# A transformer-like layer on eight cores: three w_in column blocks of the next group are loaded ahead of the down-projection, which keeps two of the five weight buffers

## The chip, the cores and the metric

The kernel runs on all 8 cores of one Trainium2 chip. Every core runs the same program on its own share of the tokens, and no core waits for another. The time of a run is the device time of the slowest core in microseconds. The kernel before took 1320.88 us (median of 3 runs, 1319.03 to 1321.81).

## The reference, cut to what matters

One layer with two sub-layers on a residual stream of width 1024. All weights are float32 in device memory and are cast to bf16 on the way in.

```python
h = rms(x, g1) * (1 + scale) + shift
p, q, k, v, gp, gn = split(h @ w_in)          # 512 | 512 | 512 | 512 | 1024 | 1024 columns
na   = attend(rms(q), rms(k), v)              # context: dense; latent: neighbourhood + cached keys
pool = pool_mixer(p)                          # windows 2/4/8/16, per-group linear map
x = x + ga * ((sigmoid(gp) * (pool @ w_pool_proj) + sigmoid(gn) * (na @ w_na_proj)) @ w_o)
h = rms(x, g2) * (1 + scale2) + shift2
u = conv3(h @ w_up)                           # 2 x 2816 columns, width-3 depthwise conv
x = x + gf * ((silu(a) * g) @ w_down)         # a, g = halves of u; w_down is 2816 x 1024
```

Outputs are the new x for prompt and sample tokens, and the prompt's k and v.

## The kernel before, in words

Each core handles three token groups one after the other, in `group(G)`: prompt group 0 (512 tokens), prompt group 1 (512 tokens) and the sample group (640 rows for attention, 512 own tokens). Here they are called P0, P1 and S. The weights don't fit on chip together, so each group streams all of them again.

**The weight ring.** `NRING = 5` buffers `R[0]` to `R[4]` of [128, 8, 512] bf16 (1 MB each) take the weights in the order in which they are used. `unit(loads)` takes the next buffer in rotation (`uidx % NRING`) and issues its load on the GpSimd (POOL) queue. A load waits until the matmuls that read the buffer's previous content are done, and GpSimd issues strictly in program order, so a load that waits holds up all later ones. GpSimd does nothing else here but issue DMAs. The Sync queue (SP) carries the loads of x and the stores of y, k and v.

**Stages of a group, in order.** (1) Units for k, v, q and p (4 loads from w_in). A software pipeline over 128-token chunks: N1 loads and normalizes x, N2 transposes it into `hT`, K1/V1 and Q1 are the projections, K2/K3/Q2/Q3 normalize and transpose k and q. Chunks 0 and 1 of P1 and S are normalized ahead of time, during the previous group's down-projection (`prefetched`). (2) Pooling and attention. (3) The gated merge (6 units) and w_o (2 units). (4) The up-projection with conv and gate: 11 units of w_up, each loaded in two halves, the second of which waits for the first to land. (5) `mod_rows(cond, 1)`: where the conditioning changes (P0 and S, not P1) two units of w_mod give the gate row GF. (6) The down-projection: for each of two column halves j, three units of w_down with 8, 8 and 6 row blocks (1 MB, 1 MB, 0.75 MB), and for each unit 4 token chunks x 8 (or 6) matmuls of 128x512, which accumulate over the three units in four PSUM banks. At the end of each j the four banks are multiplied by GF, added to x, written to one of two `ybuf` tiles and stored; a `ybuf` tile can be written again when its store has landed.

Because the ring is a plain rotation, the last units of a group and the first of the next follow each other in it. In the following table a number is a ring buffer, and in brackets is what it held before:

```
        down 1..6                                            next group's k, v, q, p
P0:     0[up 9] 1[up 10] 2[up 11] 3[mod a] 4[mod b] 0[down 1]      1[down 2] 2[down 3] 3[down 4] 4[down 5]
P1:     4[up 7] 0[up 8] 1[up 9] 2[up 10] 3[up 11] 4[down 1]        0[down 2] 1[down 3] 2[down 4] 3[down 5]
```

Of the kernel before, what the change touches and what calls it, by code (L numbers as in the profile page):

```python
# [16 lines left out]
NRING = 5  # L17
# [124 lines left out]
class Builder:  # L142
# [59 lines left out]
        self.pools[pool][1] = idx + 1  # L202
        return b

    def unit(self, loads):
        s = self.uidx % NRING
        self.uidx += 1
        R = self.R[s]
        for dfn, src in loads:
            self.ld("R%d" % s, dfn(R), src, w=[("R", s)], q="pool")  # L210
        return s
# [4 lines left out]
    def build(self):  # L216
# [100 lines left out]
                xl = self.kf[:, 2 * c:2 * c + 2, :].rearrange("p a c -> p (a c)")  # L317
                self.norm_A(xl, [("kf", 2 * c), ("kf", 2 * c + 1)], 128, c, False)

        self.group(dict(kind="p", g=0, cond=0, prefetch=pf_prompt1))  # L320
        self.group(dict(kind="p", g=1, cond=0, prefetched=True, prefetch=pf_sample))
        self.group(dict(kind="s", cond=1, prefetched=True))
        P.finish_waits("sp")
        P.emit()
        return nc
# [252 lines left out]
    def group(self, G):  # L578
        P = self.P
        kind, cond = G["kind"], G["cond"]  # L580
        win = self.w_in.rearrange("(kc p) c -> p kc c", p=128)
        if kind == "p":
            g = G["g"]
# [17 lines left out]
        G1 = self.G1F[:, cond, :]  # L601
        S1 = self.modF[:, cond, 0:8]
        G2 = self.G2F[:, cond, :]
# [3 lines left out]
        if kind == "s":  # L607
            for cc in range(4):
                self.k_transposes(self.na[:, cc, :], 128, 1152 + cc * 128, ("na", cc), 9 + cc)
        s_k = self.unit([(lambda R: R[:, :, :], win[:, :, 1024:1536])])  # L610
        s_v = self.unit([(lambda R: R[:, :, :], win[:, :, 1536:2048])])
        s_q = self.unit([(lambda R: R[:, :, :], win[:, :, 512:1024])])
        s_p = self.unit([(lambda R: R[:, :, :], win[:, :, 0:512])])
        kctx = {}

# [182 lines left out]
        for i2 in range(11):  # L798
            s = self.unit([(lambda R: R[:, :, 0:256], wup[:, :, i2 * 256:(i2 + 1) * 256]),
                           (lambda R: R[:, :, 256:512], wup[:, :, DFF + i2 * 256: DFF + (i2 + 1) * 256])])  # L800
# [38 lines left out]
        wd = self.w_down.rearrange("(kc p) c -> p kc c", p=128)  # L839
        P.alias(["ybuf0", "ybuf1"], ["pT", "T1", "T2"])  # L840
        yslot = 0
        if G.get("prefetch") is not None:
            G["prefetch"]()
        for j in range(2):
            banks = [self.bank("main") for _ in own]
            for u in range(3):
                nk_ = 8 if u < 2 else 6
                su = self.unit([(lambda R, nk_=nk_: R[:, 0:nk_, :], wd[:, 8 * u:8 * u + nk_, j * 512:(j + 1) * 512])])
                for oi in range(len(own)):
                    b = banks[oi]  # L850
                    for kk in range(nk_):
                        k = 8 * u + kk
                        self.mm(self.ps[b][:, :], self.actT[:, k, oi * 128:(oi + 1) * 128], self.R[su][:, kk, :], k == 0, k == 21,
                                r=[("R", su), ("actT", k)], w=[("ps", b)], inc=(kk == nk_ - 1))
            for oi, xi in enumerate(own):
                b = banks[oi]
                ys = yslot % 2
                yslot += 1
                yb = self.ybuf[:, ys, :]
                self.tt(yb, self.ps[b][:, :], self.GF[:, j * 512:(j + 1) * 512], ALU.mult, r=[("ps", b), "GF"], w=["ybuf%d" % ys])  # L860
                self.tt(yb, yb, self.xres[:, xi, j * 512:(j + 1) * 512], ALU.add, r=["ybuf%d" % ys, ("x", xi)], w=["ybuf%d" % ys])
                if kind == "p":
                    dst = self.yp[G["g"] * 512 + oi * 128: G["g"] * 512 + (oi + 1) * 128, j * 512:(j + 1) * 512]
                else:
                    dst = self.ys[oi * 128:(oi + 1) * 128, j * 512:(j + 1) * 512]
                self.st("yb%d" % ys, dst, yb, r=["ybuf%d" % ys])
# [273 lines left out]
```

How the kernel before makes its waits and increments, by code:

```python
                def body(engine, lst=lst):  # L126
                    for waits, fn, inc in lst:
                        for s, v in waits:
                            engine.wait_ge(self._semof(s), v)
                        if fn is None:
                            continue
                        ins = fn(engine)
                        if inc is not None:
                            if inc[0] == "e":
                                ins.then_inc(self.sem[inc[1]], 1)
                            else:
                                ins.then_inc(self.dsem[inc[1]], 16)
```

## Time and profile before

| | |
|---|---|
| median of 3 runs | 1320.88 us |
| profiled execution, its own time | 1313.06 us |
| its span on the slowest core (core 0) | 1311.5 us |
| spans of the 8 cores | 1282.8 to 1311.5 us |
| busy: TensorE (PE) / VectorE (DVE) / ScalarE (ACT) / GpSimd (POOL) | 903.2 / 687.5 / 468.1 / 136.4 us |
| granted TensorE clock, mean of core 0 | 0.857 of full |
| DMA engines' busy share, mean | 0.69 |

A row of the timeline gives start, duration, engine, line, operation, tiles and count, and in brackets how long the engine was idle before and what ended it. L150 is the matmul helper, L194 the load helper, L197 the store helper, L167 a two-tensor operation of VectorE. "DVE sb_PF" at L167 in a down-projection is the evacuation to `ybuf`, which lies in the tile PF. A DMA's "us to landing" runs from its issue until its data are in place.

### The profile page before, as it was taken

How to read it: one execution, taken by the hardware profiler on the slowest of the kernel's cores; microseconds unless marked ns; L12 is line 12 of the kernel's file. 1: busy time of each engine (PE TensorE's matmuls, PEld its weight loads, DVE VectorE, ACT ScalarE, POOL GpSimd, SP SyncE). 2: the span in 40 equal slices, each digit the busy share in tenths (PEclk: the TensorE clock that was granted, in tenths of full speed). 3: DMA queues.
4: the chain of work that ended last, by engine and by line, in shares of the span. 5: the costliest groups of instructions: out<-in, count | busy, mean ns of one | idle time of the engine just before them, and what ended most of it. 6: DMA issues, size and time to landing. Idle time of an engine off the chain costs nothing.

```text
span 1311.5 us, 17926 instructions; the slowest of 8 cores (1282.8 to 1311.5 us)
## 1 busy us (share of the span) xinstructions
PE 903.2 (69%) x5190; PEld 457.8 (35%) x5244; DVE 687.5 (52%) x1492; ACT 468.1 (36%) x953; POOL 136.4 (10%) x166
## 2 busy tenths in 40 slices
PE   0245586368979465487598884768766987488878
PEld 0122232123424222233243342325444652265533
DVE  3235542156982345633589525655555334588833
ACT  1123431034541033431455403445776212455510
POOL 3000001011211000010121110000001001111010
PEclk9977688578989777688699897879889988699989
DMA  9955507998799956419788998120129248867882
GB/s 156 147 111 85 84 9 101 159 122 108 98 138 185 187 124 107 94 13 117 96 101 110 137 175 171 62 76 14 28 37 138 42 83 113 112 81 98 120 121 81
DMA packets 174831, 135.80 MB, mean 104 GB/s; under 512 B 29193, under 2 KB 167562, under 8 KB 174738
## 3 DMA queue, kind: packets, MB, share of 16 engines
q0 software_dynamic: 150432, 111.25, 62.8%
q1 hardware_dynamic: 24306, 23.42, 6.0%
q8 instruction: 45, 0.74, 0.2%
q14 instruction: 48, 0.39, 0.1%
HBM read 235.41 MB, written 10.49 MB: 187 GB/s over the span
## 4 chain that ended last, share of the span: by engine, by line
PE 34%; DVE 21%; DMA 20%; issue 12%; ACT 10%; DVEq 1%; ACTq 0%; POOL 0%; SPq 0%; POOLq 0%
PE ps L150 34%; DMA sb_ring<-w_in 6%; DVE sb_PF L179 5%; DMA sb_ring<-w_up 4%; DMA sb_ring<-w_o 4%; ACT sb_PF L163 3%; DVE sb_PF L167 3%; DMA yp<-sb_PF 3%; ACT sb_hT L163 3%; DVE sb_hT L175 2%; DMA sb_xres<-xp 2%; DMA sb_ring<-w_mod 2%; ACT sb_ATT L163 2%; DVE sb_sq L167 2%; DVE sb_na L172 2%
## 5 line engine op out<-in xcount | busy, mean ns | idle before, releaser
L150 PE MATMUL ps<-sb_hT,sb_ring 128*128 128x512 bf16 (+3 forms) x2030 | 389.2, 344 | 63.9 <-DMA sb_ring<-w_in 23.6
L150 PEld LDWEIGHTS ps<-sb_hT,sb_ring 128*128 128x128 bf16 x2048 | 200.7, 101 | 240.0 <-issue 110.3
L179 DVE SCALAR_TENSOR_TENSOR sb_PF<-ps,sb_vecF,sb_PF 128x510 f32<-128x510 f32 (+1 forms) x352 | 209.2, 614 | 38.6 <-ACT sb_PF L163 19.3
L150 PE MATMUL ps<-sb_ring,sb_hT 128*128 128x512 bf16 (+1 forms) x372 | 116.0, 474 | 63.3 <-DVE sb_hT L175 45.4
L163 ACT ACTIVATE sb_ATT<-ps 128x320 bf16<-128x320 f32 (+3 forms) x275 | 108.9, 447 | 119.7 <-PE ps L150 65.8
L163 ACT ACTIVATE sb_PF<-ps,sb_vecF 128x512 f32<-128x512 f32 (+1 forms) x176 | 108.5, 660 | 27.2 <-PE ps L150 27.1
L150 PE MATMUL ps<-sb_ring,sb_ATT 128*128 128x512 bf16 x516 | 116.9, 387 | 0.8 <-issue 0.3
L163 ACT ACTIVATE sb_sq<-ps 128x512 f32<-128x512 f32 (+2 forms) x95 | 51.2, 539 | 146.8 <-PE ps L150 127.2
L150 PE MATMUL ps<-sb_Vaug,sb_ATT 128*128 128x65 bf16 x656 | 58.9, 204 | 61.4 <-DVE sb_ATT L167 26.4
L167 DVE TENSOR_TENSOR sb_sq<-ps,sb_sq 128x512 f32<-128x512 f32 (+1 forms) x64 | 37.9, 592 | 118.7 <-ACT sb_sq L163 97.3
L194 POOL DMA_DIRECT2D sb_ring<-w_up x66 | 57.7, 878 | 341.2 <-DMA sb_ring<-w_up 297.4
L163 ACT ACTIVATE sb_PF<-sb_PF 128x512 f32<-128x512 f32 (+1 forms) x88 | 46.1, 524 | 119.8 <-DVE sb_PF L179 119.7
L150 PEld LDWEIGHTS ps<-sb_ring,sb_hT 128*128 128x128 bf16 (+1 forms) x384 | 43.5, 118 | 124.9 <-issue 102.7
L153 PE MATMUL ps<-sb_identB,sb_xh 128*128 128x128 bf16 (+1 forms) x248 | 25.2, 241 | 79.4 <-DVE sb_hT L175 40.7
L150 PEld LDWEIGHTS ps<-sb_Vaug,sb_ATT 128*128 128x128 bf16 x656 | 41.9, 101 | 97.2 <-issue 85.9
L163 ACT ACTIVATE sb_hT<-ps,sb_modF,sb_G1F 128x128 bf16<-128x128 bf16 x68 | 31.0, 456 | 124.6 <-PE ps L153 68.4
L150 PEld LDWEIGHTS ps<-sb_ring,sb_ATT 128*128 128x128 bf16 x528 | 52.3, 99 | 65.9 <-issue 6.2
L150 PE MATMUL ps<-sb_ATT 128*128 128x320 bf16 (+1 forms) x240 | 72.8, 335 | 0.8 <-ACT sb_PF L163 0.8
L167 DVE TENSOR_TENSOR sb_PF<-ps,sb_GF 128x512 f32<-128x512 f32 x24 | 16.5, 689 | 92.2 <-PE ps L150 55.4
L163 ACT ACTIVATE sb_xh<-sb_xres 128x1024 bf16<-128x1024 f32 (+1 forms) x22 | 23.1, 1051 | 115.8 <-DVE sb_xres L167 74.0
L150 PE MATMUL ps<-sb_ring,sb_mergedT 128*128 128x512 bf16 (+1 forms) x218 | 58.4, 428 | 8.2 <-DMA sb_ring<-w_o 6.9
L167 DVE TENSOR_TENSOR sb_ATT<-sb_PF 128x512 bf16<-128x512 f32 (+1 forms) x88 | 49.2, 559 | 10.7 <-ACT sb_PF L163 1.8
(91 smaller groups left out, 892.1 us busy)
## 6 DMA issues: line engine op xcount, KB each, us to landing
sb_ring<-w_up POOLq DMA_DIRECT2D x66, 512.0 KB, 7.7
sb_ring<-w_in POOLq DMA_DIRECT2D x24, 1024.0 KB, 21.7
sb_ring<-w_mod POOLq DMA_DIRECT2D x16, 1024.0 KB, 18.4
sb_ring<-w_down POOLq DMA_DIRECT2D x12, 1024.0 KB, 20.6
sb_ring<-w_o POOLq DMA_DIRECT2D x6, 1024.0 KB, 21.3
sb_xres<-xp SPq DMA_DIRECT2D x10, 512.0 KB, 9.4
sb_ring<-w_down POOLq DMA_DIRECT2D x6, 768.0 KB, 22.6
sb_kf<-xs SPq DMA_DIRECT2D x9, 512.0 KB, 4.5
```

The source lines that it names most:

```text
L150: e.matmul(o, lhsT=l, rhs=rr, start=s, stop=t, skip_group_check=sk), r=r, w=w, inc=inc)
L153: self.P.op("pe", lambda e, o=out, i=in_, d=ident: e.transpose(o, i, d), r=r, w=w)
L163: self.P.op("act", lambda e, o=out, i=in_, f=func, kw=kw: e.activation(out=o, in_=i, func=f, **kw), r=r, w=w)
L167: self.P.op(eng, lambda e, o=out, a=a, b=b, op=op: e.tensor_tensor(out=o, in0=a, in1=b, op=op), r=r, w=w)
L172: e.tensor_scalar(out=o, in0=a, scalar1=s1, scalar2=None, op0=op0), r=r, w=w)
L175: e.tensor_scalar(out=o, in0=a, scalar1=s1, scalar2=s2, op0=op0, op1=op1), r=r, w=w)
L179: e.scalar_tensor_tensor(out=o, in0=a, scalar=s, in1=b, op0=op0, op1=op1), r=r, w=w)
L194: self.P.dma(q, skey, lambda e, o=out, i=in_: e.dma_start(out=o, in_=i), r=r, w=w)
```

## The change

`unit` gets an optional fixed buffer. The k, v and q units of the next group are loaded by `pre_units()` into buffers 0, 1 and 2, ahead of the first w_down unit and after the last w_up (and w_mod) unit. In P0 and P1 the six w_down units alternate between buffers 4 and 3 (4, 3, 4, 3, 4, 3). The next group starts with `uidx = 3`: its p unit goes to buffer 3 and the merge units follow in rotation. S, which has no next group, keeps the rotation over all five buffers in its down-projection.

```diff
-    def unit(self, loads):
-        s = self.uidx % NRING
-        self.uidx += 1
+    def unit(self, loads, slot=None):
+        if slot is None:
+            s = self.uidx % NRING
+            self.uidx += 1
+        else:
+            s = slot
...
+        def pre_units():
+            win = self.w_in.rearrange("(kc p) c -> p kc c", p=128)
+            return (self.unit([(lambda R: R[:, :, :], win[:, :, 1024:1536])], slot=0),
+                    self.unit([(lambda R: R[:, :, :], win[:, :, 1536:2048])], slot=1),
+                    self.unit([(lambda R: R[:, :, :], win[:, :, 512:1024])], slot=2))
...
+        G0["prefetch"] = lambda: (G1.__setitem__("pre_units", pre_units()), pf_prompt1())
+        G1["prefetch"] = lambda: (G2.__setitem__("pre_units", pre_units()), pf_sample())
...
-        s_k = self.unit([(lambda R: R[:, :, :], win[:, :, 1024:1536])])
-        s_v = self.unit([(lambda R: R[:, :, :], win[:, :, 1536:2048])])
-        s_q = self.unit([(lambda R: R[:, :, :], win[:, :, 512:1024])])
+        if G.get("pre_units") is not None:
+            s_k, s_v, s_q = G["pre_units"]
+            self.uidx = 3
+        else:
+            s_k = self.unit([(lambda R: R[:, :, :], win[:, :, 1024:1536])])
...
+        f2i = [0]
         if G.get("prefetch") is not None:
             G["prefetch"]()
         for j in range(2):
             banks = [self.bank("main") for _ in own]
             for u in range(3):
                 nk_ = 8 if u < 2 else 6
-                su = self.unit([(lambda R, nk_=nk_: R[:, 0:nk_, :], wd[:, 8 * u:8 * u + nk_, j * 512:(j + 1) * 512])])
+                f2i[0] += 1
+                su = self.unit([(lambda R, nk_=nk_: R[:, 0:nk_, :], wd[:, 8 * u:8 * u + nk_, j * 512:(j + 1) * 512])],
+                               slot=(3 + f2i[0] % 2) if G.get("prefetch") is not None else None)
```

## Rows read from the trace of the kernel before

**Rows 1.** The page: the chain of work that ended last, by engine.
```profile
PE 34%; DVE 21%; DMA 20%; issue 12%; ACT 10%; DVEq 1%; ACTq 0%; POOL 0%; SPq 0%; POOLq 0%
```
**Rows 2.** The timeline of GpSimd around the down-projection of P0.
```profile
368.58 1.76 POOL L194 DMA_DIRECT2D sb_ring<-w_mod  x2
370.32 0.90 POOL L194 DMA_DIRECT2D sb_ring<-w_down  x1
373.48 0.88 POOL L194 DMA_DIRECT2D sb_ring<-w_down  x1 [2.26 <-PE ps L150]
384.84 0.82 POOL L194 DMA_DIRECT2D sb_ring<-w_down  x1 [10.48 <-PE ps L150]
...
397.12 0.87 POOL L194 DMA_DIRECT2D sb_ring<-w_down  x1 [9.58 <-PE ps L150]
...
414.99 0.88 POOL L194 DMA_DIRECT2D sb_ring<-w_in  x1 [6.09 <-PE ps L150]
...
427.46 0.87 POOL L194 DMA_DIRECT2D sb_ring<-w_in  x1 [6.42 <-PE ps L150]
```
**Rows 3.** The same timeline around the down-projection of P1.
```profile
727.21 2.58 POOL L194 DMA_DIRECT2D sb_ring<-w_down  x3
732.03 0.88 POOL L194 DMA_DIRECT2D sb_ring<-w_down  x1 [2.23 <-PE ps L150]
743.26 0.88 POOL L194 DMA_DIRECT2D sb_ring<-w_down  x1 [10.35 <-PE ps L150]
```
**Rows 4.** The timeline of PE: up- and down-projections, and each next group's first projections.
```profile
399.00 39.62 PE L150 MATMUL ps<-sb_ring,sb_ATT 128*128 128x512 bf16 x172 [0.16 <-issue]
438.45 0.61 PE L153 MATMUL ps<-sb_identB,sb_xh 128*128 128x128 bf16 x8
457.21 5.48 PE L150 MATMUL ps<-sb_ring,sb_hT 128*128 128x512 bf16 x16 [18.14 <-DVE sb_hT L175]
...
701.70 7.07 PE L150 MATMUL ps<-sb_hT,sb_ring 128*128 128x512 bf16 x32 [0.51 <-DMA sb_ring<-w_up]
...
742.56 38.15 PE L150 MATMUL ps<-sb_ring,sb_ATT 128*128 128x512 bf16 x172
780.54 0.61 PE L153 MATMUL ps<-sb_identB,sb_na 128*128 128x128 bf16 x8
...
795.00 3.57 PE L150 MATMUL ps<-sb_ring,sb_hT 128*128 128x512 bf16 x8 [11.14 <-DVE sb_hT L175]
```
**Rows 5.** DMA issues of 396.5 to 399, then 742 to 745: count, size, us to landing.
```profile
sb_ring<-w_down POOLq DMA_DIRECT2D x1, 1024.0 KB, 28.4
...
sb_ring<-w_down POOLq DMA_DIRECT2D x1, 1024.0 KB, 22.6
```
**Rows 6.** DMA issues in S, of 1241 to 1243, then 1251 to 1252.5.
```profile
sb_ring<-w_down POOLq DMA_DIRECT2D x1, 1024.0 KB, 10.2
...
sb_ring<-w_down POOLq DMA_DIRECT2D x1, 768.0 KB, 8.1
```
**Rows 7.** DMA issues of 427 to 429 (q of P1), and 414 to 416 (k).
```profile
sb_ring<-w_in POOLq DMA_DIRECT2D x1, 1024.0 KB, 35.1
...
sb_ring<-w_in POOLq DMA_DIRECT2D x1, 1024.0 KB, 25.3
```
**Rows 8.** Busy time by stretch: us, PE, PEld, DVE, ACT, POOL, granted clock, DMA share, GB/s.
```profile
385.00:399.00 14.00, 7.47 (x19) 2.00 (x18) 6.91 (x11) 2.03 (x4) 2.41 (x3) 0.76 1.14 189
418.00:437.00 19.00, 18.89 (x88) 8.63 (x89) 5.36 (x8) 0.00 (x0) 2.62 (x3) 1.00 1.16 196
480.00:505.00 25.00, 14.08 (x56) 6.21 (x58) 13.98 (x30) 10.20 (x22) 0.34 (x1) 0.66 0.23 61
700.00:727.00 27.00, 19.54 (x82) 8.17 (x82) 23.51 (x34) 12.97 (x20) 4.14 (x5) 0.94 0.82 102
```
**Rows 9.** The chain of waits at the two group starts: start, us, what.
```profile
437.87 9.95 DMA yp<-sb_PF
...
464.71 8.30 DMA sb_xres<-xp
...
483.05 4.13 DMA sb_xres<-xp
...
780.76 9.00 DMA yp<-sb_PF
```
**Rows 10.** The page's DMA issues: y stores of P0/P1, and of S.
```profile
yp<-sb_PF SPq DMA_DIRECT2D x16, 256.0 KB, 8.3
...
ys<-sb_PF SPq DMA_DIRECT2D x8, 256.0 KB, 2.0
```

More of the change, by code:

```diff
@@ L318, in pf_sample @@
                 self.norm_A(xl, [("kf", 2 * c), ("kf", 2 * c + 1)], 128, c, False)
-        self.group(dict(kind="p", g=0, cond=0, prefetch=pf_prompt1))
-        self.group(dict(kind="p", g=1, cond=0, prefetched=True, prefetch=pf_sample))
-        self.group(dict(kind="s", cond=1, prefetched=True))
+        def pre_units():
[3 more added lines that the diff above has]
+                    self.unit([(lambda R: R[:, :, :], win[:, :, 512:1024])], slot=2))
+        G0 = dict(kind="p", g=0, cond=0)
+        G1 = dict(kind="p", g=1, cond=0, prefetched=True)
+        G2 = dict(kind="s", cond=1, prefetched=True)
+        G0["prefetch"] = lambda: (G1.__setitem__("pre_units", pre_units()), pf_prompt1())
+        G1["prefetch"] = lambda: (G2.__setitem__("pre_units", pre_units()), pf_sample())
+        self.group(G0)
+        self.group(G1)
+        self.group(G2)
         P.finish_waits("sp")
@@ L609, in group @@
                 self.k_transposes(self.na[:, cc, :], 128, 1152 + cc * 128, ("na", cc), 9 + cc)
-        s_k = self.unit([(lambda R: R[:, :, :], win[:, :, 1024:1536])])
-        s_v = self.unit([(lambda R: R[:, :, :], win[:, :, 1536:2048])])
-        s_q = self.unit([(lambda R: R[:, :, :], win[:, :, 512:1024])])
+        if G.get("pre_units") is not None:
[3 more added lines that the diff above has]
+            s_k = self.unit([(lambda R: R[:, :, :], win[:, :, 1024:1536])])
+            s_v = self.unit([(lambda R: R[:, :, :], win[:, :, 1536:2048])])
+            s_q = self.unit([(lambda R: R[:, :, :], win[:, :, 512:1024])])
         s_p = self.unit([(lambda R: R[:, :, :], win[:, :, 0:512])])
```

## The prediction

> **What bounds the kernel now.** I read the chain of work that ended last first: no engine has more than about a third of it, and DMA has a fifth [rows 1]. So the kernel goes from bound to bound, and only the stretch around the edit counts: from the last w_up units of P0 and P1 to the first projections of P1 and S. Next I read three things of that stretch.
>
> PE's timeline: the down-projection of P0 is one unbroken run, 399.00 to 438.6; that of P1 starts 0.16 us or less after the up-projection and runs 742.56 to 780.7 [rows 4]. It has no wait for weights. A unit of 32 matmuls costs about 7.0 us (38.15 us for the 176 matmuls of a down-projection, which the trace records as 172; also 7.07 for 32), one of 24 about 5.3 us.
>
> GpSimd's timeline: the k unit of P1 is already issued at 415.0 and q at 427.5, both inside the down-projection [rows 2]. k lands at 415.0 + 25.3 = 440.3 and q at 427.5 + 35.1 = 462.6 [rows 7], while K1 starts at 457.21 and its wait was ended by VectorE's write of `hT`, not by a weight [rows 4]. At P1's end the first projection, at 795.00, waits for `hT` too. The stall that the change aims at is therefore nearly absent: the rotation is a prefetch.
>
> DMA: from 385 to 437 the engines are saturated (share 1.14 and 1.16), and only after 480 idle (0.23) [rows 8]. What the weights cost there is bandwidth. The loads land one behind the other: d5 of P0 (call the w_down units d1 to d6) is issued at 397.1 and lands 28.4 us later, at 425.5 [rows 5], and k at 440.3. Between these two are 0.75 MB (d6) and 1 MB (k), so 14.8 / 1.75 = 8.5 us per MB. In P1 d5 is issued at 743.3 and lands at 765.9 [rows 5]; from 727.2 on, half a MB of w_up and 4.75 MB of w_down have landed by then, 38.7 / 5.25 = 7.4 us per MB.
>
> **The change, part by part.**
>
> *Issue times.* The reuse rule gives them from existing rows. In P0 k, v, q take buffers 0, 1, 2, as d1, d2, d3 did, so they are issued at 370.3, 373.5 and 384.8 [rows 2]. d1 now needs buffer 4, which the second w_mod unit frees: 397.1, the time of d5 before. d2 (buffer 3, free earlier) follows at 398. In P1 k, v, q are issued at 727.2, 732.0 (buffer 1, freed by w_up 10) and 743.3 (buffer 2, freed by the very last w_up unit) [rows 3]. d1's buffer 4 has long been free, but GpSimd stands at q, so d1 goes at 744 and d2 at 745, after the up-projection's matmuls, where before three units were issued at 727.2.
>
> *Head wait, P0.* Ahead of d1 lie 3 MB of w_in in place of 3.75 MB of w_down ahead of d5. Landing: 425.5 - 0.75 x 8.5 = 419. PE waits from 399 to 419: 20 us. d2 lands about 8 us later, 427.
>
> *Head wait, P1.* Up to and with d1, 0.5 + 3 + 1 = 4.5 MB at 7.4: 727.2 + 33.3 = 760.5. k, v and q come at intervals in which the queue may be shorter than before, at most some 4 us; I take 762. PE waits 742.6 to 762: 19.5 us. d2 at 770.
>
> *Two buffers.* Then d(n+2) is only issued when unit n's matmuls are done. One load into a lightly used queue takes 10.2 us for 1 MB and 8.1 for 0.75 MB [rows 6], against 7.0 or 5.3 us of matmuls. P0: d1 runs 419 to 426, d2 427 to 434; d3 is issued at 426, lands at 435 (behind d2), runs to 440.5; d4 issued 434, lands 444.5, runs to 451.5; d5 issued 440.5, lands behind d4 at 452.5, runs to 459.5; d6 issued 451.5, lands 460, runs to 465.5. Before, it ended at 438.4: +27 us. P1 by the same steps: d1 762 to 769, d2 770 to 777, d3 lands 777.5 and runs to 783, d4 787.5 to 794.5, d5 795.5 to 802.5, d6 803 to 808. Before: 780.5, +27.5. So of each 27 some 20 are the head wait and 7 to 8 the two buffers.
>
> *Clock.* The clock row of P0's light stretch shows 0.76 where PE was busy for 7.47 of 14 us [rows 8], and P0's 172 records take 39.62 us where P1's take 38.15, at full clock all along [rows 4]: 1.5 us for a start after thin work. P1 gets this too, and the later gaps of 1 to 4 us resemble those of 700 to 727, at 0.94 [rows 8]. I put 3 us for both groups, bounds 0 and 20 (a third of the 110 us of matmul work at half clock).
>
> *Gains at the group starts.* At each, VectorE's evacuation stands still until a y store lands, 9.95 us at 437.87 and 9.00 us at 780.76, and the next `hT` and projection wait behind it [rows 9]. These stores run beside 3 or 4 MB of queued w_in. Afterwards only p (issued when d6's matmuls end) and the w_pool_proj half stand beside them. A store takes 2.0 us on a quiet queue [rows 10]; I take 4.5. Gains: 5.5 and 4.5 us, bounds 1 and 8 each. The x load of P1's third chunk, 8.30 us at 464.71, is late on the chain; the fourth takes 4.13 at 483.05 after the queue has emptied [rows 9]. Gain 4, bounds 0 and 4. In S the x loads aren't on the chain at that place: 0, at most 4. k, v, q resident: 0, since no projection waits for them. Sum 14.
>
> The p unit is issued 27 us later, but needed only some 60 us after the group starts, at the pooling stage; its cover holds by 40 us. The merge units follow in the same rotation as before. The number and size of DMAs are unchanged, so GpSimd's and SP's own issue time is too. S has no new wait of its own. P0 up to 370 is untouched.
>
> *Sum.* 27 + 27.5 + 3 - 14 = +43.5 us. On the profiled execution, 1313.1 + 43.5 = 1356.6. The runs shown have a median 7.8 us above it, so I predict 1364.
>
> *The skill beside it.* Loads from GpSimd land in issue order in P0 here, which is what puts d1 behind w_in [rows 2, 5, 7]. The Trainium skill, "DMA: Bandwidth & Descriptors", section "Two DMAs through the same engine are not ordered", says that within one queue of one engine descriptors start in order but may finish otherwise; start order is enough for the head wait. By the other part alone, if d1 could finish ahead of 3 MB, the wait would fall away, which is the last rival below.
>
> **The rivals.**
>
> *Two buffers suffice (10%).* While one unit is multiplied the next lands, and only the head waits remain: 20 + 19.5 + 3 - 14 = +28, time 1349. For it: units of saturated stretches land every 7.4 to 8.5 us per MB, close to 7.0. Against it: the load isn't issued until the matmuls have freed the buffer, so it pays issue and latency, 10.2 us in S. The Trainium skill's "Trainium Kernel Development and Optimization", section "Best Practices", advises double buffering to overlap DMA with compute; it holds only where one load is shorter than one unit's compute, which rows 6 deny.
>
> *The clock falls (12%).* Waits of 20 us and then gaps put more of the down-projection at half clock. The bound of 20 us for 3, and with longer matmuls partly hiding the loads: +60, time 1381. For it: 0.66 and 0.76 in thin stretches. Against: 0.94 with gaps of 3 us [rows 8].
>
> *A wash (5%).* The bytes of the whole stretch are unchanged and DMA is saturated, so the later group might get back in landing times what the down-projection loses: 1321. Against: before, no projection waited for w_in, so there is little to get back.
>
> *Faster (3%).* d1 and d2 are served at once beside the w_in loads, and w_down isn't late. Then only the two-buffer stalls, about 15, stand against the starts' bounds of 8 + 8 + 4 + 4 = 24: -9, time 1312. It decides the sign once the head wait is under some 4 us per group, at the two points where PE goes from up- to down-projection. Against it: d5's 28.4 us [rows 5].
>
> **How the numbers follow.** My forecast has 70%: its own range from +28 (head waits 16 each, stalls 5 each, gains 14) to +60 (head waits 24, stalls 11, clock 5, gains 13 and a little for cores that drift). The range given, 1342 to 1385, leaves out the wash, the faster case and the extremes of the clock. Faster by over 0.2%: 0.03; within 0.2% (2.6 us, about what can be told from no change): 0.02; slower: 0.95.
>
> **What would show it.** In the profile after: GpSimd issues three w_in loads ahead of the first w_down; PE idles 16 to 24 us at the start of both down-projections, released by DMA sb_ring<-w_down, and again 2 to 4 us before the fourth unit; each down-projection ends 25 to 30 us later against its last w_up matmul. The y stores of the second half take 3 to 6 us in place of 8 to 10. K1's wait is again ended by `hT`. The prediction is wrong if the first w_down lands within 8 us of its issue, or if K1 starts over 15 us sooner after the last down matmul.

## The result, and the profile after

| | before | after |
|---|---|---|
| median of 10 runs | 1318.80 us | 1368.57 us |
| ratio | | 1.0369 (95%: 1.0343 to 1.0395), slower |
| profiled execution, its own time / span | 1313.06 / 1311.5 us | 1367.1 / 1365.6 us |
| mean span of the 8 cores | 1296.9 us | 1351.3 us |
| granted TensorE clock, slowest core | 0.857 | 0.842 |

The medians are over all ten runs, and the ratio is of the fast ones alone, without those in which four cores show a lower granted clock.

The forecast was 1364 us (+43.5 us); measured are +49.8 us between the medians and +54 us between the two profiled executions. Some 4 us of the 54 may come from the choice of executions: the profiled one before lies 5.7 us under its median of ten, the profiled one after 1.5 us. Both kernels move the same 135.80 MB.

The page of the changed kernel: the chain that ended last, by engine. DMA has 27% where it had 20% [rows 1].
```profile
PE 33%; DMA 27%; DVE 18%; issue 11%; ACT 9%; DVEq 1%; ACTq 0%; POOL 0%; SPq 0%; POOLq 0%
```
GpSimd's timeline around P0's down-projection (after, core 5, the slowest). It answers to [rows 2]: three w_in loads first, then two w_down loads at 399, and from there one load at a time.
```profile
374.35 0.90 POOL L194 DMA_DIRECT2D sb_ring<-w_in  x1
376.47 0.88 POOL L194 DMA_DIRECT2D sb_ring<-w_in  x1 [1.22 <-PE ps L150]
390.12 0.88 POOL L194 DMA_DIRECT2D sb_ring<-w_in  x1 [12.77 <-PE ps L150]
399.01 1.75 POOL L194 DMA_DIRECT2D sb_ring<-w_down  x2 [8.01 <-PE ps L150]
434.61 0.82 POOL L194 DMA_DIRECT2D sb_ring<-w_down  x1 [33.85 <-PE ps L150]
441.51 0.88 POOL L194 DMA_DIRECT2D sb_ring<-w_down  x1 [6.09 <-PE ps L150]
453.48 0.87 POOL L194 DMA_DIRECT2D sb_ring<-w_down  x1 [11.09 <-PE ps L150]
460.08 0.82 POOL L194 DMA_DIRECT2D sb_ring<-w_down  x1 [5.73 <-PE ps L150]
478.77 0.88 POOL L194 DMA_DIRECT2D sb_ring<-w_in  x1 [17.87 <-PE ps L153]
```
The last row is p's load, the only one of w_in that is left for the group start.

PE's timeline of the same core: P0's and then P1's down-projection, each with the first projection of the next group. Where one block of 172 recorded matmuls stood [rows 4], there are now three or four, each ahead of it a wait that a w_down load ended; the first is 21.93 and 16.28 us.
```profile
424.27 16.70 PE L150 MATMUL ps<-sb_ring,sb_ATT 128*128 128x512 bf16 x64 [21.93 <-DMA sb_ring<-w_down]
444.37 15.16 PE L150 MATMUL ps<-sb_ring,sb_ATT 128*128 128x512 bf16 x56 [3.40 <-DMA sb_ring<-w_down]
464.68 13.56 PE L150 MATMUL ps<-sb_ring,sb_ATT 128*128 128x512 bf16 x56 [5.15 <-DMA sb_ring<-w_down]
478.07 0.61 PE L153 MATMUL ps<-sb_identB,sb_xh 128*128 128x128 bf16 x8
489.34 6.23 PE L150 MATMUL ps<-sb_ring,sb_hT 128*128 128x512 bf16 x16 [10.66 <-DVE sb_hT L175]
...
792.26 15.33 PE L150 MATMUL ps<-sb_ring,sb_ATT 128*128 128x512 bf16 x64 [16.28 <-DMA sb_ring<-w_down]
809.02 5.34 PE L150 MATMUL ps<-sb_ring,sb_ATT 128*128 128x512 bf16 x24 [1.43 <-DMA sb_ring<-w_down]
819.62 15.30 PE L150 MATMUL ps<-sb_ring,sb_ATT 128*128 128x512 bf16 x64 [5.26 <-DMA sb_ring<-w_down]
836.18 5.34 PE L150 MATMUL ps<-sb_ring,sb_ATT 128*128 128x512 bf16 x24 [1.26 <-DMA sb_ring<-w_down]
...
849.22 5.50 PE L150 MATMUL ps<-sb_ring,sb_hT 128*128 128x512 bf16 x16 [4.54 <-DVE sb_hT L175]
```
What wins back is the group start: the chain's y stores take 2.04 and 3.10 us in place of 9.95 and 9.00 [rows 9]; the third chunk's x load (the second row) still takes 7.27. On all 8 cores the first two y stores of the second half are issued 2.1 and 0.7 us before the last w_down matmul ends, and p's load 0.5 us after it.
```profile
477.48 2.04 DMA yp<-sb_PF
497.52 7.27 DMA sb_xres<-xp
...
839.38 3.10 DMA yp<-sb_PF
```
Single cores differ by 30 us in either kernel, so the account below is a mean over the 8 cores of one profiled execution each, read from each core's PE timeline. "Head wait" runs from the last matmul ahead of the down-projection (filler matmuls not counted) to its first; "length" from its first matmul to the end of its last; "start gap" from there to the next group's first projection.

| us, mean of 8 cores | before | after | e1 | e2 | e3 | e4 | e6 | e7 | e8 | e9 |
|---|---|---|---|---|---|---|---|---|---|---|
| P0 head wait | 0.4 | 21.3 | 7.4 | 7.1 | 7.7 | 0.0 | 0.1 | 0.5 | 17.8 | 20.9 |
| P0 length | 40.0 | 51.6 | 51.6 | 50.9 | 66.0 | 40.2 | 40.0 | 40.5 | 42.1 | 49.5 |
| P1 start gap | 18.2 | 11.2 | 16.4 | 11.2 | 11.0 | 9.8 | 17.3 | 9.8 | 19.3 | 11.1 |
| P1 until its down-projection | 275.7 | 277.6 | 275.8 | 272.8 | 275.0 | 282.4 | 275.6 | 274.8 | 273.6 | 276.7 |
| P1 head wait | -0.2 | 18.7 | -0.2 | 11.3 | -0.1 | -0.2 | 18.2 | -0.1 | 16.2 | 18.6 |
| P1 length | 38.2 | 51.0 | 51.2 | 52.0 | 62.5 | 38.2 | 50.3 | 39.3 | 41.3 | 51.2 |
| S start gap | 13.6 | 6.9 | 11.9 | 7.2 | 7.0 | 6.8 | 7.0 | 6.8 | 15.5 | 7.1 |
| S until its down-projection | 469.7 | 469.4 | 470.2 | 468.7 | 470.1 | 472.6 | 470.4 | 471.7 | 469.8 | 470.4 |

Before to after: head waits 20.9 + 18.9, lengths 11.6 + 12.8, start gaps -7.0 - 6.7, everything else +4 (P0 ahead of 398, P1's middle, S): 54, the difference of the mean spans. Of the lengths, 8.5 and 7.7 us are idle time of PE, and the rest is slower matmuls.

### The profile page after: what moved, and what is told of

The parts are those of the page before. It is cut to its first block, busy times and chain, and to the rows that moved or that the text cites. A ratio compares the mean times of both kernels' runs of the same rounds, so it can differ in the third digit from the quotient of the medians.

```text
span 1365.6 us, 17975 instructions; the slowest of 8 cores (1337.0 to 1365.6 us)
## 1 busy us (share of the span) xinstructions
PE 924.5 (68%) x5244; PEld 461.2 (34%) x5244; DVE 687.8 (50%) x1492; ACT 468.9 (34%) x953; POOL 136.4 (10%) x166
## 2 busy tenths in 40 slices
DMA packets 174831, 135.80 MB, mean 99 GB/s; under 512 B 29193, under 2 KB 167562, under 8 KB 174738
## 4 chain that ended last, share of the span: by engine, by line
PE 33%; DMA 27%; DVE 18%; issue 11%; ACT 9%; DVEq 1%; ACTq 0%; POOL 0%; SPq 0%; POOLq 0%
PE ps L150 32%; DMA sb_ring<-w_up 8%; DMA sb_ring<-w_down 6%; DMA sb_ring<-w_in 6%; DVE sb_PF L179 5%; DMA sb_ring<-w_o 3%; ACT sb_PF L163 3%; DVE sb_PF L167 2%; DMA sb_ring<-w_mod 2%; DMA sb_xres<-xp 2%; ACT sb_hT L163 2%; ACT sb_ATT L163 2%; DVE sb_hT L175 2%; DVE sb_sq L167 2%; DVE sb_na L172 1%
## 5 line engine op out<-in xcount | busy, mean ns | idle before, releaser
L179 DVE SCALAR_TENSOR_TENSOR sb_PF<-ps,sb_vecF,sb_PF 128x510 f32<-128x510 f32 (+1 forms) x352 | 209.3, 614 | 41.3 <-ACT sb_PF L163 22.0
L150 PE MATMUL ps<-sb_ring,sb_ATT 128*128 128x512 bf16 x528 | 126.6, 405 | 54.7 <-DMA sb_ring<-w_down 54.7
L150 PE MATMUL ps<-sb_ring,sb_hT 128*128 128x512 bf16 (+1 forms) x384 | 121.3, 482 | 48.0 <-DVE sb_hT L175 31.2
L163 ACT ACTIVATE sb_sq<-ps 128x512 f32<-128x512 f32 (+2 forms) x95 | 51.2, 539 | 146.6 <-PE ps L150 127.1
L150 PE MATMUL ps<-sb_ATT 128*128 128x320 bf16 (+1 forms) x240 | 72.9, 335 | 0.8 <-ACT sb_PF L163 0.8
L163 ACT ACTIVATE sb_xh<-sb_xres 128x1024 bf16<-128x1024 f32 (+1 forms) x22 | 23.1, 1051 | 113.8 <-DVE sb_xres L167 72.9
## 6 DMA issues: line engine op xcount, KB each, us to landing
sb_ring<-w_down POOLq DMA_DIRECT2D x12, 1024.0 KB, 10.9
sb_ring<-w_o POOLq DMA_DIRECT2D x6, 1024.0 KB, 18.9
```

The lines of the kernel that those rows point to most:

```text
L150: e.matmul(o, lhsT=l, rhs=rr, start=s, stop=t, skip_group_check=sk), r=r, w=w, inc=inc)
L163: self.P.op("act", lambda e, o=out, i=in_, f=func, kw=kw: e.activation(out=o, in_=i, func=f, **kw), r=r, w=w)
L179: e.scalar_tensor_tensor(out=o, in0=a, scalar=s, in1=b, op0=op0, op1=op1), r=r, w=w)
```

## The experiments

Ratios are to the kernel before, run on the same chip in the same job. The changed kernel's own is 1.037.

**e1: the two buffers alone.** k, v and q are loaded at their old place, w_down alternates between buffers 4 and 3.
```diff
-        G0["prefetch"] = lambda: (G1.__setitem__("pre_units", pre_units()), pf_prompt1())
-        G1["prefetch"] = lambda: (G2.__setitem__("pre_units", pre_units()), pf_sample())
+        G0["prefetch"] = pf_prompt1
+        G1["prefetch"] = pf_sample
...
+            if G.get("after2"):      # set for G1 and G2
+                self.uidx = 0
```


> The down-projections of P0 and P1 alternate between buffers 4 and 3 as in the changed kernel, but k, v and q are loaded at their old place, behind the sixth w_down unit (into buffers 0, 1, 2). My theory (head wait behind 3 MB of w_in, plus two-buffer stalls): no head wait in P1 and one of about 8 us in P0 (its first w_down unit must wait for the buffer of the second w_mod unit, then 10 us of load); the length of each down-projection stays near 50 us as in the changed kernel against 38 to 40 before. Sum about +23 us, ratio 1.018 (1.012 to 1.024). Rival (the two buffers are the whole cost, the order of the loads is nothing): ratio 1.037. Rival (order is everything, two buffers suffice): 1.006 or less, down-projections of 40 us.

Measured: 1343.9 us, ratio 1.0245 (1.0229 to 1.0261), just above the expected range. The head wait in P1 is gone, in P0 it is 7.4 us, and the lengths are those of the changed kernel. So about two thirds of the loss stays when the early loads are taken out. Part of that, 10.2 us, is that the start gaps lose most of their gain (16.4 and 11.9 us against 11.2 and 6.9), because k, v and q are again in the queue when y is stored. Both rivals fall.

**e2: the order without the bytes.** Each early unit loads one of its eight row blocks; the rest of k's, v's and q's weights is left out.
```diff
-            return (self.unit([(lambda R: R[:, :, :], win[:, :, 1024:1536])], slot=0),
+            return (self.unit([(lambda R: R[:, 0:1, :], win[:, 0:1, 1024:1536])], slot=0),
...
```


> The changed kernel, but each of the three early units loads one of its eight row blocks only (128 KB in place of 1 MB), so k, v and q are projected with leftover weights and the outputs that depend on them are not the reference's. All waits and the order of issue stay; 2.6 MB of the 3 MB ahead of the first w_down unit go. My theory says that the head wait has two floors: the bytes ahead of it, and the issue behind q, which waits for the last w_up unit's matmuls (P1) or for w_mod's (P0), plus a load of 10 us. Without the bytes head waits of 10 to 11 us remain (21 and 19 with them, mean of the cores), so about -19 us against the changed kernel, ratio 1.022 (1.016 to 1.028). Rival (the issue wait alone makes the head wait): no change, 1.037. Rival (bytes alone): head waits near 0, ratio 1.006 to 1.01.

Measured: 1340.98 us, ratio 1.0215 (1.0197 to 1.0234). Head waits are 7.1 us (P0, where I had expected 10 to 11) and 11.3 us (P1), so of 21.3 and 18.7 us the bytes make 14 and 7. The rest is the issue wait and one load; in P0 it is nearly the same in e1 (7.4), e2 (7.1) and e3 (7.7), the three runs with little or no w_in ahead of the first w_down unit. Both single-cause rivals fall.

**e3: the first two w_down units ahead of k, v, q.**
```diff
+            for u_ in range(2):
+                early[u_ + 1] = self.unit([(lambda R: R[:, 0:8, :], wd[:, 8 * u_:8 * u_ + 8, 0:512])],
+                                          slot=(3 + (u_ + 1) % 2))
             G["prefetch"]()
```


> The changed kernel with one order swapped: the first two w_down units are issued ahead of k, v, q, the other four behind as before. My theory (the DMA queue is saturated and serves loads in order): the head wait goes (P1: 0; P0: about 8 us, for the w_mod buffer), but the third w_down unit now waits behind the 3 MB, 15 to 24 us; P0's down-projection ends about 10 us later than in the changed kernel, P1's about 6 us sooner. Sum: no gain, ratio 1.036 to 1.042. Rival (the head wait is only a matter of what stands in GpSimd's line): the swap removes it, 35 to 40 us less, ratio 1.01.

Measured: 1355.94 us, ratio 1.0332 (1.0309 to 1.0354), under the expected range. The chain of waits in P0 (core 6, the slowest) shows the wait in its new place: the first w_down load lands after 10.46 us, the third one, issued behind 3 MB of w_in, only after 24.86.
```profile
399.76 10.46 DMA sb_ring<-w_down
419.84 24.86 DMA sb_ring<-w_down
452.73 10.91 DMA sb_ring<-w_down
477.68 2.94 DMA yp<-sb_PF
```
Head waits fall to 7.7 and -0.1 us, lengths rise to 66.0 and 62.5. P0's sum of both is nearly unchanged (73.7 against 72.9), P1's falls by 7 (62.4 against 69.7), where I had worked out 6; the expected ratio was too high since I had put P0 10 us worse. The rival's 1.01 is excluded: the wait follows the bytes wherever they are put.

**e6: the change at the step from P1 to S only.** It also moves the ring by one buffer in P1, so that q no longer waits for the last w_up unit.
```diff
-        G0["prefetch"] = lambda: (G1.__setitem__("pre_units", pre_units()), pf_prompt1())
+        G0["prefetch"] = pf_prompt1
+        G1["fix"] = True                 # w_down in buffers 4 and 3 for G1 only
```


> The change only at the step from P1 to S; P0 keeps the rotation over five buffers. With this the ring stands one buffer further in P1: q's buffer is freed by w_up 10 and not by the last w_up unit, so the first w_down unit is issued some 10 us earlier, before the up-projection's last matmuls. My theory (bytes and issue wait give nearly the same floor in P1; from 727 on 4.5 MB at 7.4 us per MB land at 760): head wait in P1 17 us (15 to 20) as in the changed kernel (18.7), down-projection 51 us, first projection of S after 7 us. Sum 17 + 13 - 7 = +23 us, ratio 1.018 (1.014 to 1.022); P0's part of the cost absent, so about half of the whole. Rival (in P1 the stand behind q is what counts): head wait 7 us, ratio 1.010.

Measured: 1337.02 us, ratio 1.0151 (1.0127 to 1.0174). GpSimd's timeline (core 2, the slowest) shows the first w_down issued at 727.7, behind the three w_in loads; the second waits for w_up's last buffer.
```profile
721.37 1.77 POOL L194 DMA_DIRECT2D sb_ring<-w_in  x2
726.86 0.88 POOL L194 DMA_DIRECT2D sb_ring<-w_in  x1 [3.72 <-PE ps L150]
727.73 0.88 POOL L194 DMA_DIRECT2D sb_ring<-w_down  x1
740.14 0.88 POOL L194 DMA_DIRECT2D sb_ring<-w_down  x1 [11.53 <-PE ps L150]
```
On average the head wait is 18.2 us against 18.7, although the issue wait is gone. With e2 (11.3 us with the issue wait and without the bytes) this shows two floors in P1, of which the bytes are the higher. The ratio lies in the lower part of the expected range. One step costs 1.5% and both cost 3.7%, so P1's step is somewhat less than half of the whole.

**e8: four halves in place of two buffers.** Same memory, w_down in units of four row blocks.
```diff
+            for u in range(6 if halves else 0):
+                nk_ = 4 if u < 5 else 2
+                key = hk4[hn % 4]        # (4, 0), (4, 1), (3, 0), (3, 1)
+                hn += 1
+                Rb = self.R[key[1]][:, 4 * key[2]:4 * key[2] + nk_, :]
...
```


> The changed kernel, but buffers 4 and 3 are used as four halves: w_down comes in units of 4 row blocks (0.5 MB, the last of each j 0.25 MB), each issued when the matmuls of the half-unit four before it are done. Same bytes, same memory. Theory (the gaps of 8.5 and 7.7 us within the down-projections come from loads that start only when a whole 1 MB buffer is free): gaps fall to 2 to 6 us each, what remains being bandwidth (8 us per MB against 7 us of matmuls), the clock loss falls with them, head waits shrink by 2 to 4 us since the first half lands sooner. Sum -8 to -18 us against the changed kernel, ratio 1.027 (1.022 to 1.031). Rival (bandwidth is the gap, not the buffers): gaps and time as in the changed kernel, 1.036.

Measured: 1357.54 us, ratio 1.0293 (1.0270 to 1.0317). Within the down-projections the mean idle time falls from 8.5 and 7.7 us to 1.4 and 0.9, the lengths to 42.1 and 41.3, so the gaps came from the reuse of whole buffers and not from bandwidth. PE's timeline of P0 (core 2, the slowest):
```profile
422.28 20.94 PE L150 MATMUL ps<-sb_ring,sb_ATT 128*128 128x512 bf16 x88 [18.30 <-DMA sb_ring<-w_down]
444.35 7.07 PE L150 MATMUL ps<-sb_ring,sb_ATT 128*128 128x512 bf16 x32 [1.13 <-DMA sb_ring<-w_down]
452.22 12.25 PE L150 MATMUL ps<-sb_ring,sb_ATT 128*128 128x512 bf16 x56 [0.80 <-DMA sb_ring<-w_down]
464.31 0.61 PE L153 MATMUL ps<-sb_identB,sb_xh 128*128 128x128 bf16 x8
485.26 6.32 PE L150 MATMUL ps<-sb_ring,sb_hT 128*128 128x512 bf16 x16 [20.35 <-DVE sb_hT L175]
```
But of the 25 us that the shorter head waits and lengths give, the start gaps take back 16.7 (19.3 and 15.5 us, longer even than before the change). The y store on the chain is slow again, 9.57 us:
```profile
466.31 9.57 DMA yp<-sb_PF
493.54 4.04 DMA sb_xres<-xp
```
GpSimd's timeline shows what stands beside it: p's load goes out just ahead of this store, where in the changed kernel it went out behind it (478.77, store at 477.48).
```profile
465.14 0.91 POOL L194 DMA_DIRECT2D sb_ring<-w_in  x1 [12.47 <-PE ps L153]
```
The loads didn't move, the stores did. The last half-unit has 8 matmuls where the last unit has 24, so the four PSUM banks are ready together at the end. On all 8 cores the first two y stores are issued 0.4 and 1.8 us after the last w_down matmul, not 2.1 and 0.7 us before it; the second, behind p's load, takes 6.8 to 10.9 us, where in the changed kernel the first two took 2.0 to 3.7. Whether e8 would keep its 16.7 us if p's load waited for the stores was not run.

**e9: PE busy during the head wait.**
```diff
+            for i_ in range(80):
+                self.mm(self.ps[bw][:, :], self.actT[:, 0, 0:128], self.actT[:, 1, 0:512], i_ == 0, i_ == 79,
+                        r=[("actT", 0), ("actT", 1)], w=[("ps", bw)])
```


> The changed kernel with 80 further matmuls of 128x512 (their result is read by nobody) between the last gate-row matmul and the first w_down matmul of P0 and P1, 17 us at full clock, so that PE is busy while it waits for the first w_down unit. It sizes the clock term: the down-projections' matmuls took 43.1 and 43.3 us of busy time in the changed kernel against 40.0 and 38.2 before. Theory: half of these 8 us is the start after the idle head wait and goes, 41 and 40.5 us; the other half, after the later gaps, stays. Where the 80 matmuls last longer than the head wait (up to 3 us) this takes the gain back: ratio 1.035 (1.031 to 1.039). Rival (the clock has nothing to do with the head wait): busy time unchanged at 43.

Measured: 1366.66 us, ratio 1.0359 (1.0332 to 1.0385), not to be told from the changed kernel. The time in which the w_down matmuls run (length less idle) goes from 43.1 to 40.9 us in P0, and only from 43.3 to 42.6 in P1. On core 7, the slowest, the first 64 matmuls take 13.97 us where the changed kernel's core 5 needed 16.70:
```profile
404.75 19.91 PE L150 MATMUL ps<-sb_ATT 128*128 128x512 bf16 x80
425.71 13.97 PE L150 MATMUL ps<-sb_ring,sb_ATT 128*128 128x512 bf16 x64 [1.05 <-DMA sb_ring<-w_down]
440.90 5.34 PE L150 MATMUL ps<-sb_ring,sb_ATT 128*128 128x512 bf16 x24 [1.21 <-DMA sb_ring<-w_down]
454.13 15.66 PE L150 MATMUL ps<-sb_ring,sb_ATT 128*128 128x512 bf16 x64 [7.90 <-DMA sb_ring<-w_down]
470.44 5.34 PE L150 MATMUL ps<-sb_ring,sb_ATT 128*128 128x512 bf16 x24 [0.65 <-DMA sb_ring<-w_down]
```
After the gap of 7.90 us, 64 matmuls take 15.66 again, while the gaps of 1.05 and 1.21 us cost nothing. The clock rows of the 8 cores say how far the filling went. Up to the first gap, the clock stood at its lower level for 0.4 us in place of 4.3 in P0, and for 1.6 in place of 3.9 in P1; behind it for 4.3 in place of 5.0, and for 6.5 in place of 5.6. So the start's share of the clock loss is real in both, about 2 us in P0 and 1 in P1, where later waits take most of it back. A gain of this size can't be seen in the end time.

**e4: four ybuf tiles on the kernel before.** This asks whether the change's one gain can be had without its cost.
```diff
-        self.ybuf = self.PF[:, 2048:3072].rearrange("p (s c) -> p s c", s=2)
+        self.ybuf = [self.PF[:, 2048:2560], self.PF[:, 2560:3072], self.PF[:, 3072:3584], self.PF[:, 0:512]]
...
-                ys = yslot % 2
+                ys = yslot % 4
```


> The kernel before with four ybuf tiles in place of two (the third behind the second in PF, the fourth in the conv scratch, which is free by then), nothing else. It tests the one gain that the change did bring: the evacuations no longer wait for y stores that share the DMA engines with the next group's w_in. Theory: at the starts of P1 and S the first projection comes 5 to 8 us sooner after the last w_down matmul (18.2 and 13.6 us before, mean of the cores; 11.2 and 6.9 in the changed kernel); q's landing takes back a few us in P1. Sum about -12 us, ratio 0.991 (0.986 to 0.996). Rival (the chunk's x load or q's landing ends last anyway): 1.0.

Measured: 1309.61 us, ratio 0.9972 (0.9958 to 0.9987), a miss. The start gaps fall by 8.4 and 6.8 us as expected, but 2.9 come back in S and 6.7 in P1: from its first projection until its attention starts 78.1 us pass in place of 71.1. On core 0 the third chunk's x load, 8.30 us before [rows 9], now takes 14.25, as it stands in the same traffic earlier.
```profile
457.65 14.25 DMA sb_xres<-xp
482.29 4.27 DMA sb_xres<-xp
```

**e7: four ybuf tiles, and P1's x loads of chunks 2 and 3 first.**
```diff
+        if kind == "p" and pref:
+            for c in (2, 3):
+                self.ld("x%d" % c, self.xres[:, c, :], self.xp[g * 512 + c * 128: g * 512 + (c + 1) * 128, :], w=[("x", c)])
```


> The kernel before with four ybuf tiles and, in P1, the x loads of chunks 2 and 3 issued at the group's start, ahead of those of chunks 0 and 1 (which are already normalized) and of the v and k stores that SP issues in between. With four ybuf tiles alone the first projection came 8.4 and 6.8 us sooner, but the chunk stage of P1 grew by 7.0 us: its third chunk's x is issued about 15 us after the start and then waits in the DMA traffic of w_in. Theory: the chunk stage goes from 78 back to 65 to 70 us, ratio 0.987 (0.982 to 0.992). Rival (q, v or p of w_in land last, the traffic is the bound and not the order): chunk stage stays at 75 to 78, ratio 0.997.

Measured: 1304.29 us, ratio 0.9900 (0.9880 to 0.9920), in the expected range and better than both kernels. Until P1's attention starts 69.7 us pass in place of e4's 78.1, so it was the order in which SP issues the loads. In SP's timeline all four x loads now go out ahead of the v store:
```profile
442.38 4.53 SPq L197 DMA_DIRECT2D yp<-sb_PF  x4
447.00 2.76 SPq L194 DMA_DIRECT2D sb_xres<-xp  x4
461.42 0.40 SPq L197 DMA_DIRECT2D nv<-sb_kf  x1
```
With the y stores and x loads out of the way, a load of w_in is what PE waits for. In the kernels before and after, no projection at these group starts waits for w_in, on any core. In e4 and e7 one of P1 does on most cores, on the slowest core of e7 (core 4) for 10.77 us:
```profile
471.16 7.48 PE L150 MATMUL ps<-sb_ring,sb_hT 128*128 128x512 bf16 x24 [10.77 <-DMA sb_ring<-w_in]
```
So the wait that the change was meant to remove appears only once the one for the y stores is gone. What an earlier w_in load would give on top of e7 was not run.

## Why the prediction was right

*The stall that the change aims at was absent.* Confirmed: before the change no projection at the starts of P1 and S waits for w_in, on any core. In the changed kernel, with k, v and q resident, the first projections still wait for `hT` (10.66 us in the row of 489.34), and the start gap shrinks by no more than the y stores explain.

*Head waits.* Predicted 20 and 19.5, measured 20.9 and 18.9 more than before. e2, e3 and e6 show the mechanism: a saturated queue in which the first w_down unit stands behind 3 MB. The working by landing time per MB was sound. In P1 it was so because the bytes were the higher of two floors.

*Two buffers.* Predicted 7 to 8 us of gaps per group; measured idle time within the down-projections is 8.5 and 7.7. e8 removes nearly all of it with the same memory and bytes. Its place was less regular than worked out: in P0 the wait ahead of the fourth unit, put at 4 us, is 1.9 to 6.8 us on seven cores, and core 5 waits ahead of the third and the fifth.

*Clock: the term that was mis-sized.* I put 3 us for both groups. The matmuls themselves took 43.1 and 43.3 us in place of 40.0 and 38.2: 8.2 us. With it, the two down-projections end 32.5 and 31.7 us later against their up-projections, where I had put 27 and 27.5 and 25 to 30 as the sign. I had read the clock of gaps of 3 us in the up-projection [rows 8] as harmless. In the changed kernel (core 5) the clock is 0.57 in the head wait and 0.80 to 0.88 in the three blocks of matmuls that follow, between its two levels of 1.2 and 2.4 GHz by turns:
```profile
399.00:424.00 25.00, 1.09 (x2) 0.29 (x2) 3.20 (x6) 4.06 (x7) 1.75 (x2) 0.57 1.15 191
424.00:441.00 17.00, 16.70 (x64) 6.86 (x64) 0.00 (x0) 0.00 (x0) 0.82 (x1) 0.83 0.34 47
...
444.00:460.00 16.00, 15.16 (x56) 6.07 (x56) 5.45 (x8) 0.00 (x0) 0.87 (x1) 0.80 0.83 139
464.00:478.00 14.00, 13.32 (x56) 5.81 (x57) 2.68 (x4) 0.00 (x0) 0.00 (x0) 0.88 0.37 72
```
In the mean of the 8 cores, the clock stood at the lower level for 3.6 us (P0) and 0 (P1) of the down-projections before, and for 9.3 and 9.5 us after. Matmuls ran at about half the speed there (0.39 us each against 0.215), so half of the added 15.2 us, 7.6, is an estimate of what they lost by it: nearly all of the 8.2. What the term is worth in the end time no run shows: e9 gave back about 3 us of it and the ratio did not move beyond its interval. The upper bound of 20 us had no sound working: the two down-projections hold 76 us of matmuls (2 x 38.15), not 110.

*Gains.* The stores gave 13.7 us where I had 10, the x load of the third chunk nothing where I had 4 (7.27 us after; the stretch until P1's attention 70.9 against 71.1). The sum of the gains, 14, was right by two errors that cancel, which is luck.

*The whole sum.* In mean spans it reads 39.8 (heads) + 16.2 (two buffers) + 8.2 (clock) - 13.7 (gains) + 3.8 (the rest), some 54, against 39.5 + 15 + 3 - 14 + 0 = 43.5. Half of the difference is the clock.

*What is left over.* P1's and P0's other stretches are 4 us longer in one execution, among them 2 us in P1's up-projection, whose halves are loaded one behind the other. I have no experiment on it. It may be no effect of the change: P0 ahead of its down-projection took 396.7 us before and 398.2 after, and 397.3 to 400.4 in the other eight executions, and the 4 us are about what the profiled executions differ by from their medians. It stays open.

*The rivals.* "Two buffers suffice" fell with e1: the buffers alone cost 2.4%. "The clock falls" was right in direction and held 8 of its 20 us. The wash and the faster case did not occur, and e3 excludes the latter's mechanism, w_down served beside or ahead of queued w_in loads. The Trainium skill's "DMA: Bandwidth & Descriptors", section "Two DMAs through the same engine are not ordered", says that descriptors of one queue on one engine start in order; e3's rows agree, where the third w_down load, issued behind 3 MB of w_in, lands after 24.86 us. The Trainium skill's "Trainium Kernel Development and Optimization", section "Best Practices", advises double buffering. With two whole buffers 8.5 and 7.7 us of waits stayed here, with the same memory as four halves 1.4 and 0.9.

## What to carry to other kernels

Before a load is moved ahead, look for the wait it is to remove: in a rotating ring the next stage's weights are prefetched already, and what counts is whether the DMA queue is full at that point. In a full queue an early load is paid by whatever stands behind it (here 3 MB made 14 and 7 us of the two head waits, and the stand in GpSimd's line the rest), and taking buffers from the current stage adds a reuse wait wherever one load (10.2 us) is longer than the compute of one unit (7.0 us). When a queue drains sooner or later, follow the small transfers that share it (here y stores, 2 to 10 us, and x loads, 4 to 14 us): they were where the only gains of this study lay. A gain at one of them reappears as a wait at the next: the x load behind the y store (e4), a w_in load behind both (e7). Look also at what is issued just ahead of a small store: p's 1 MB load, issued about 1 us behind or ahead of it, went with 2 or with 7 to 11 us for it in the traces of the changed kernel and of e8, though no run changed this order alone.

## What the runs showed of the hardware that was not expected

PE's clock fell and rose again several times within one down-projection. In P0 of the changed kernel (core 5) the matmuls behind the waits of 21.93, 3.40 and 5.15 us start at the lower level and rise to the upper one within the block:
```profile
424.30:429.80 5.50, 5.50 (x14) 1.92 (x15) 0.00 (x0) 0.00 (x0) 0.00 (x0) 0.50 0.43 73
429.80:441.00 11.20, 11.17 (x52) 4.89 (x50) 0.00 (x0) 0.00 (x0) 0.82 (x1) 1.00 0.28 30
```
So 56 matmuls took 15.16 and 13.56 us against 12.3 at the upper level (56 x 0.219). In P1 a wait of 1.43 us cost nothing: the 24 matmuls behind it took 5.34 us. Filling a wait of 20 us with matmuls kept the clock up in P0 (13.97 us for 64), but the later wait of 7.9 us lost it again.
